# Depthwise convolution of q and k by 64x64 quarter-array matmuls over two channel blocks at once

## The edit

A C item now covers two channel blocks and 512 tokens. Each 128-row diagonal weight is replaced by 64-row by 64-column ones: for every tap there are four matmuls, one for each half of the input rows (`ih`) and each half of the output rows (`oh`), each 64x64 with 512 columns. The input half decides the PSUM bank, so a bank holds halves of both blocks; the biases are laid out to match. The matmul count of the convolution goes from 5 for each block to 20 for each pair. The diagonal weights of a head are built by two VectorE operations with broadcast operands where there were twenty. A pair waits until all former units are evicted. A head's 24 items (16 Q units, 8 pairs) are spread over the 32 steps: one in each step of pass 1, and one in each even step of pass 2, none in its odd steps. The loads of the weights `wqk` are moved to match.

```diff
--- before.py
+++ after.py
@@ -65,7 +65,9 @@
     p[:, P_MG:P_MG + 8] = np.asarray(inp["mlstm_norm_g"][0], np.float32).reshape(8, 128).T
     cw = np.asarray(inp["conv_qk_w"][0], np.float32)
     p[:, P_CW:P_CW + 80] = cw.reshape(5, 16, 128).transpose(2, 1, 0).reshape(128, 80)
-    p[:, P_CB:P_CB + 16] = np.asarray(inp["conv_qk_b"][0], np.float32).reshape(16, 128).T
+    cb = np.asarray(inp["conv_qk_b"][0], np.float32).reshape(8, 2, 2, 64)
+    slots = np.stack([cb[:, 0, 0], cb[:, 1, 0], cb[:, 1, 1], cb[:, 0, 1]], 1)
+    p[:, P_CB:P_CB + 16] = slots.reshape(16, 128).T
     bm = np.asarray(inp["b_merge"][0], np.float32)
     p[:, P_BM:P_BM + 16] = bm.reshape(2, 8, 128).transpose(2, 0, 1).reshape(128, 16)
     gb = np.zeros((2, 2, 4), np.float32)
@@ -100,17 +102,32 @@
     y_d = dt("y", [NSEQ, S, D], F32, "ExternalOutput")
 
 
-    units = []
-    for kind, ci in (("Q", 2), ("Q", 3), ("C", 2), ("Q", 0), ("C", 3), ("Q", 1), ("C", 0), ("C", 1)):
-        units += [(kind, ci, g) for g in range(NG)]
+    def both(kind, c0, g):
+        return [(kind, c0, g), (kind, c0 + 1, g)]
+
+    units = both("Q", 2, 0)
+    for g in range(1, NG):
+        units += both("Q", 2, g) + both("C", 2, g - 1)
+    units += both("Q", 0, 0) + both("C", 2, NG - 1)
+    for g in range(1, NG):
+        units += both("Q", 0, g)
+    for g in range(NG):
+        units += both("C", 0, g)
     unit_at = {u: k for k, u in enumerate(units)}
 
-    units0 = [("Q", ci, 0) for ci in (2, 3)]
+    starts = [k for k, u in enumerate(units) if u[0] == "Q" or u[1] % 2 == 0]
+    in_step = {}
+    for i, k in enumerate(starts):
+        in_step[i if i < NT else NT + 2 * (i - NT)] = (k,) if units[k][0] == "Q" else (k, k + 1)
+
+    units0 = both("Q", 2, 0)
     for g in range(1, NG):
-        units0 += [("Q", 2, g), ("Q", 3, g), ("C", 2, g - 1), ("C", 3, g - 1)]
-    units0 += [("C", ci, NG - 1) for ci in (2, 3)] + [("Q", ci, g) for ci in (0, 1) for g in range(NG)] + [("C", ci, g) for ci in (0, 1) for g in range(NG)]
+        units0 += both("Q", 2, g) + both("C", 2, g - 1)
+    units0 += both("C", 2, NG - 1) + [("Q", ci, g) for ci in (0, 1) for g in range(NG)]
+    for g in range(NG):
+        units0 += both("C", 0, g)
     unit0_at = {u: k for k, u in enumerate(units0)}
-    UNDER = {5: 1, 6: 1, 9: 1, 10: 1, 11: 1, 12: 1, 13: 1, 14: 1, 15: 1}
+    UNDER = {5: 1, 6: 1, 9: 1, 10: 1, 11: 2, 13: 1, 14: 1, 15: 2}
     K0 = sum(UNDER.values())
 
     def unit_of(H, k):
@@ -121,7 +138,8 @@
 
     slot_of = {2: 0, 3: 1, 0: 0, 1: 1}
     Q_LAST = unit_at[("Q", 1, NG - 1)] + 1
-    W_AT = (Q_LAST - NT + 1, Q_LAST - NT + 2)
+    K_LAST = unit_at[("Q", 3, NG - 1)] + 1
+    W_AT = (0, 2 * (starts.index(Q_LAST - 1) - NT) + 1)
 
     with contextlib.ExitStack() as es:
         def tile(stack, name, shape, ty=F32):
@@ -131,6 +149,7 @@
             stack.enter_context(nc.sbuf_tensor(name, [128, nbytes // 2], BF16))
 
         identb = tile(es, "identb", [128], BF16)
+        idenths = tile(es, "idenths", [64], BF16)
         identf = tile(es, "identf", [128])
         masks = tile(es, "masks", [2, 128])
         onesf = tile(es, "onesf", [128])
@@ -177,7 +196,7 @@
             tgs = tile(st, "tgs", [2, 256])
             junkh = tile(st, "junkh", [256], BF16)
             yb = tile(st, "yb", [2, 256], BF16)
-            diag = tile(st, "diag", [4, 5, 128], BF16)
+            diag = tile(st, "diag", [4, 5, 64], BF16)
 
         with contextlib.ExitStack() as st:
             pad(st, "padb0", 49312)
@@ -391,20 +410,29 @@
                     e.wait_ge(wk_ld, 16 * (H + 1))
                 if k == place(H, ("Q", 0, 0)):
                     e.wait_ge(wqk_ld, 16 * (H + 1))
-                if n >= 2:
-                    e.wait_ge(a_un, n - 1)
-                out = ps_unit[n % 2]
                 if kind == "Q":
+                    if n >= 2:
+                        e.wait_ge(a_un, n - 1)
+                    out = ps_unit[n % 2]
                     if H == 0:
                         e.wait_ge(a_xt, 2 * (g + 1))
                         e.wait_ge(v_xt, 2 * (g + 1))
                     mm(out, [(wqk[:, c, ci * 128:(ci + 1) * 128], xT[:, c, g * 512:(g + 1) * 512]) for c in range(8)]).then_inc(p_un, 1)
-                else:
+                elif ci % 2 == 0:
                     if k == place(H, ("C", 2, 0)):
                         e.wait_ge(v_dg, H + 1)
                         e.wait_ge(g_zero, H // NH + 1)
-                    e.wait_ge(a_un, H * NU + place(H, ("Q", ci, min(g + 1, NG - 1))) + 1)
-                    mm(out, [(diag[:, ci, j, :], qkpre[:, slot_of[ci], g * 512 + j:g * 512 + j + 512]) for j in range(5)]).then_inc(p_un, 1)
+                    e.wait_ge(a_un, n)
+                    e.wait_ge(a_un, H * NU + place(H, ("Q", ci + 1, min(g + 1, NG - 1))) + 1)
+                    for j in range(5):
+                        col = slice(g * 512 + j, g * 512 + j + 512)
+                        for oh in range(2):
+                            for ih in range(2):
+                                rows, s = slice(ih * 64, ih * 64 + 64), (oh + ih) % 2
+                                ins = e.matmul(ps_unit[ih][oh * 64:oh * 64 + 64, :], diag[rows, ci + s, j, :], qkpre[rows, s, col],
+                                               start=(j == 0), stop=(j == 4))
+                                if j == 4 and oh == 1:
+                                    ins.then_inc(p_un, 1)
 
             def y_slot(H, k):
                 t = k - 6
@@ -478,7 +506,8 @@
                         ins = e.transpose(out[:, j * 128:(j + 1) * 128], kt[:, 2 + j, tc_], identb[:, :])
                     ins.then_inc(p_kt, 1)
                     if h + 1 < NH:
-                        unit(H + 1, i)
+                        for k in in_step.get(i, ()):
+                            unit(H + 1, k)
                     else:
                         u_unit(sq, i)
                     if h > 0:
@@ -552,7 +581,8 @@
                         ins.then_inc(p_pp, 1)
                         scores(H, t + 1)
                     if h + 1 < NH:
-                        unit(H + 1, NT + t)
+                        for k in in_step.get(NT + t, ()):
+                            unit(H + 1, k)
                     else:
                         u_unit(sq, NT + t)
                     y_slot(H, t)
@@ -857,6 +889,7 @@
             e.memset(mhalf[:, :], -0.5)
             e.wait_ge(c_in[0], 16)
             e.tensor_copy(identb[:, :], cst[:, 0:128])
+            e.tensor_tensor(idenths[:, :], cst[:, 0:64], cst[:, 64:128], ALU.add)
             e.tensor_copy(identf[:, :], cst[:, 0:128])
             e.tensor_copy(masks[:, :, :], cst[:, 128:384].rearrange("p (a b) -> p a b", a=2))
             e.tensor_copy(onesf[:, :], cst[:, 384:512])
@@ -890,10 +923,10 @@
 
             def diagonals(H):
                 e.wait_ge(p_un, H * NU)
-                for ci in range(4):
-                    cg = (0 if ci < 2 else 8) + (H % NH) * 2 + ci % 2
-                    for j in range(5):
-                        ins = e.tensor_scalar(diag[:, ci, j, :], identb[:, :], par[:, P_CW + cg * 5 + j:P_CW + cg * 5 + j + 1], None, ALU.mult)
+                for c0 in (0, 2):
+                    at = P_CW + (4 * c0 + (H % NH) * 2) * 5
+                    ins = e.tensor_tensor(diag[:, c0:c0 + 2].rearrange("p a b m -> p (a b) m"), idenths[:, :].unsqueeze(1).broadcast_to([128, 10, 64]),
+                                          par[:, at:at + 10].unsqueeze(2).broadcast_to([128, 10, 64]), ALU.mult)
                 ins.then_inc(v_dg, 1)
 
             def gates(sq):
@@ -1030,7 +1063,7 @@
                             for k in range(2 * NT, NSL):
                                 y_evac(H - 1, k)
                                 y_tile(H - 1, k)
-                    if i == 2 and h + 1 < NH:
+                    if i == 1 and h + 1 < NH:
                         diagonals(H + 1)
                 n_states(H)
                 k_scale(H, True, 0)
@@ -1159,7 +1192,7 @@
 
             def load_wqk(H, half):
                 if H > 0:
-                    e.wait_ge(p_un, (H - 1) * NU + Q_LAST)
+                    e.wait_ge(p_un, (H - 1) * NU + (K_LAST if half == 0 else Q_LAST))
                 h = H % NH
                 if half == 0:
                     e.dma_start(out=wqk[:, :, 256:512], in_=rows(win_d, 3072 + h * 256, 256)).then_inc(wk_ld, 16)
@@ -1200,7 +1233,7 @@
                                         ALU.mult, ALU.mult).then_inc(g_cf, 1)
                     if t in W_AT and h < NH - 2:
                         load_wqk(H + 2, W_AT.index(t))
-                    if t == W_AT[0] and h == NH - 2:
+                    if t == W_AT[1] and h == NH - 2:
                         e.wait_ge(p_un, (H + 1) * NU + Q_LAST)
                         e.dma_start(out=wua[:, :, :], in_=rows(win_d, 0, 512)).then_inc(wua_ld, 16)
                     if h == NH - 1 and t in (4, 8, 12):
```

## What the kernel has to compute

```python
D_MODEL, BATCH, SEQ = 1024, 16, 2048
MLSTM_HEADS, HEAD_DIM, CONV_WIDTH, CHUNK = 4, 256, 5, 128

def centred_depthwise_conv(x, w, b):          # x: [B, S, C], w: [5, C]
    y = lax.conv_general_dilated(x, w[:, None, :], window_strides=(1,),
        padding=[(2, 2)], dimension_numbers=('NWC', 'WIO', 'NWC'), feature_group_count=C)
    return y + b

def hybrid_layer(x, ...):
    h = rms_norm(x, norm_pre_g)
    proj = einsum('bsd,de->bse', h, w_in)
    u_a, z_a, q, k, v, o, z_b, gates, g_a, g_b = split(proj)
    y_a = pooling branch(u_a) * silu(z_a)
    qk = silu(centred_depthwise_conv(concatenate([q, k], -1), conv_qk_w, conv_qk_b))
    q, k = split(qk, 2, axis=-1)
    # per head: chunkwise mLSTM, one scan forward and one backward, chunks of 128 tokens
    hb = mlstm_direction(q, k, v, i0, f0) + flip(mlstm_direction(flip(q), ...))
    y_b = head_norm(hb) * sigmoid(o) * silu(z_b)
    merged = sigmoid(g_a + b0) * (y_a @ w_proj_pool) + sigmoid(g_b + b1) * (y_b @ w_proj_mlstm)
    return x + rms_norm(merged @ w_out, norm_post_g)
```

## Where the time went without the edit

| | |
|---|---|
| time, median of 3 runs | 1857.53 us (1852.91 to 1858.64) |
| span of the profiled execution, slowest core | 1858.1 us |
| spans of the eight cores | 1844.5 to 1858.1 us |
| TensorE matmul busy | 1745.6 us, 94% of the span |
| VectorE busy | 903.5 us, 49% |
| ScalarE busy | 769.9 us, 41% |
| GpSimd busy | 466.8 us, 25% |
| TensorE on the chain that ended last | 82% of the span |

### Its profile

How to read it: one execution, slowest core, us unless ns; L and a number is a source line. 1 busy time by engine, 2 the same in 40 slices (tenths; PEclk the granted TensorE clock), 3 DMA queues, 4 the chain that set the end, 5 groups by cost and what they waited for, 6 DMA issues and landing times.

```text
span 1858.1 us, 34727 instructions; the slowest of 8 cores (1844.5 to 1858.1 us)
## 1 busy us (share of the span) xinstructions
PE 1745.6 (94%) x10290; PEld 929.8 (50%) x10290; DVE 903.5 (49%) x2421; ACT 769.9 (41%) x1656; POOL 466.8 (25%) x659
## 2 busy tenths in 40 slices
PE   4899999999999999998779999999999999999986
PEld 3445555656555444443333456556565554444432
DVE  5346757576574311113661676675756642111134
ACT  4555555555543211113444555555554432111122
POOL 3102213031232033323550031220302221332234
PEclk9999999999999999999999999999999999999999
DMA  8420301213112724425771111030130163433246
GB/s 193 94 35 1 47 13 24 32 21 53 23 25 28 87 23 46 46 23 125 237 227 16 21 25 24 13 47 13 24 47 13 24 67 48 46 34 35 23 136 226
DMA packets 142642, 106.20 MB, mean 57 GB/s; under 512 B 70144, under 2 KB 129664, under 8 KB 142464
## 3 DMA queue, kind: packets, MB, share of 16 engines
q0 software_dynamic: 127920, 51.42, 24.0%
q1 hardware_dynamic: 14544, 52.57, 8.9%
HBM read 138.62 MB, written 16.78 MB: 84 GB/s over the span
## 4 chain that ended last, share of the span: by engine, by line
PE 82%; DMA 5%; DVE 4%; issue 4%; POOL 2%; ACT 2%; SPq 0%; POOLq 0%; DVEq 0%; ACTq 0%
PE ps_u L363 33%; PE ps_b L363 22%; PE ps_n L363 12%; PE ps_p L363 6%; PE ps_s L363 5%; DMA xin<-x 3%; PE ps_y L363 3%; DVE yo L1111 1%; DVE diag L896 1%; DMA wv<-w_in 1%; PE ps_n L598 1%; PE ps_s L478 1%; PE ps_y L418 1%; POOL rso L1261 1%; POOL yo L1266 1%
## 5 line engine op out<-in xcount | busy, mean ns | idle before, releaser
L363 PE MATMUL ps_u<-xT,wqk 128*128 128x512 bf16 x1024 | 243.4, 384 | 10.6 <-ACT qkt L673 7.1
L363 PE MATMUL ps_b<-wog,xT 128*128 128x512 bf16 x1024 | 241.9, 379 | 0.0
L1242 POOL TENSOR_TENSOR mgT<-tA,tB 128x512 bf16<-128x512 f32 x64 | 80.8, 1263 | 324.8 <-DVE tB L1098 324.8
L1199 POOL TENSOR_SCALAR cbf<-cst,gx 128x512 bf16<-128x512 f32 x120 | 83.2, 694 | 308.2 <-DVE cst L966 282.5
L363 PE MATMUL ps_u<-qkpre,diag 128*128 128x512 bf16 x640 | 158.6, 381 | 1.6 <-ACT qkt L673 0.8
L363 PEld LDWEIGHTS ps_u<-xT,wqk 128*128 128x128 bf16 x1024 | 96.7, 99 | 110.9 <-issue 17.8
L363 PEld LDWEIGHTS ps_b<-wog,xT 128*128 128x128 bf16 x1024 | 96.8, 98 | 102.0
L698 ACT CAST qkpre<-ps_u 128x512 bf16<-128x512 f32 x128 | 75.0, 587 | 144.7 <-PE ps_u L363 144.7
L966 DVE SCALAR_TENSOR_TENSOR cst<-cst,gx,ps_p 128x512 f32<-128x512 f32 x168 | 125.6, 747 | 13.8 <-DVE ktok L1021 2.8
L1096 DVE SCALAR_TENSOR_TENSOR tA<-tA,ps_u 128x512 f32<-128x512 f32 x32 | 22.0, 689 | 184.6 <-ACT tA L673 184.6
L1021 DVE COPY ktok<-ps_s 128x256 bf16<-128x256 bf16 x128 | 37.2, 291 | 150.3 <-PE ps_s L478 149.2
(11 more groups left out here) (211 smaller groups left out, 3417.2 us busy)
## 6 DMA issues: line engine op xcount, KB each, us to landing
xin<-x SPq DMA_DIRECT2D x32, 512.0 KB, 7.9
xre<-x SPq DMA_DIRECT2D x32, 512.0 KB, 4.6
y<-yo SPq DMA_DIRECT2D x32, 512.0 KB, 3.0
wqk<-w_in POOLq DMA_DIRECT2D x16, 512.0 KB, 7.4
wog<-w_in POOLq DMA_DIRECT2D x16, 512.0 KB, 7.4
w<-w_in POOLq DMA_DIRECT2D x32, 256.0 KB, 5.4
wv<-w_in POOLq DMA_DIRECT2D x8, 512.0 KB, 5.6
wza<-w_in POOLq DMA_DIRECT2D x8, 512.0 KB, 5.7
```

What stands on the lines that cost most here:

```text
L363: ins = e.matmul(out, l, r, start=(i == 0), stop=(i == n - 1))
L1199: e.tensor_scalar(cbf[:, (t + 1) % 2, :, 0:256], cst32[:, m % 2, :, :], gxs(GS, 0, h, t + 1), 1.0, ALU.mult, ALU.mult).then_inc(g_cf, 1)
L1242: e.tensor_tensor(mgT[:, oc, g * 512:(g + 1) * 512], tA[:, k, :], tB[:, k, :], ALU.add).then_inc(g_mg, 1)
```

## Measured

New time over old: 1.0087, so slower.

The changed kernel took 1875.17 us, the kernel before 1857.53 us; the ratio is 1.0087 with a 95% interval of 1.0068 to 1.0106. It became slower by 0.9%, where 0.8% faster was forecast.

The account below looks back on a forecast made before the run. It took TensorE, 94% busy, as the limit: 4 us for each of six heads, 24 us, less 6 us of eviction waits and 5 us of array changes, some 13 to 15 us off, gave 1843 us, range 1818 to 1886.

Parts of the forecast that it names:

- the four quarter-array matmuls of a tap stream together: Convolution pairs: twenty quarter-array matmuls replace ten full ones of 2.2 to 2.5 us; no row showed whether four quarters stream together.
- about 70: Convolution on TensorE, whole kernel: about 70 us less to do, from 158.6 us held by 640 matmuls.
- The pace behind the forecast: Issue of quarter matmuls on TensorE: starts about 56 ns apart, as in 128-column transposes, so twenty take about 1.2 us.
- pass 1 keeps its length: Pass 1 of a head: twelve projections stay and four units are swapped for four pairs of the same length.
- loses 1 us by two diagonal builds in place of twenty: Pass 1 of a head: two diagonal builds for the 3.34 us of twenty free about 1 us.
- the units run back to back ahead of the first head cost 3 us in each sequence: Back-to-back units: a pair takes both banks, each eviction 689 ns, TensorE waits about 3 us in each of two sequences.
- most of the freed TensorE time in pass 2 would not reach the end: Pass 2: the numerator waits for the former hst, so emptied steps take about 3.5 us; pass 2 from 65.8 to 62.8 us.
- changes between full and quarter arrays cost 5 us: TensorE switching between full and quarter arrays: an allowance of 5 us against the gain.
- The forecast's own terms (24 - 6 - 5): Whole kernel: 24 us gained over six heads, less 6 us eviction waits and 5 us array changes; some 13 to 15 us off.
- The strongest way to the other side: Only two quarters stream at a time, pairs keep 2.2 us and lengthen eight steps per head: 1885 us; slower overall given 0.20.

## Afterwards

### Why the prediction was wrong

The main cause of the slower kernel: a pair of channel blocks fills two PSUM banks at once where a block filled one, and projections and convolutions had only these two banks. Around each sequence's first head too little other work stands between them, so TensorE stopped for evictions on ScalarE, and its clock fell. These stretches lost 24.3 us, more than the 9.3 us that the change won elsewhere. With the pairs put into two more banks there, the rest of the order as it was, the kernel took about 1839 us: 0.9889 (0.9868 to 0.9911) of the kernel before, where the changed kernel took 1.0087. TensorE's idle time in these stretches (the two ahead of pass 1 counted from their first gate matmul) fell by 22 us and its busy time, for the same matmuls at a higher clock, by 10 us. The idle time ahead of convolution matmuls was 1.6 us before, 27.3 us in the changed kernel and 15.5 us with the two more banks. With the new order and its waits kept but full-width matmuls in place of quarters, the kernel took 1924.0 us and had the same 27 us idle; so the quarters themselves are a gain, 49 us in that order.

The steps of the prediction, one by one:

- That the four quarter-array matmuls of a tap stream together, the assumption it called the main one: right. In the kernel with more banks, where each half of a pair has its own bank name, the timeline of TensorE shows four quarter matmuls starting within 0.01 us and the next four 0.2 us later:

```profile
114.52 0.37 PE L458 MATMUL ps_b<-qkpre,diag 64*64 64x512 bf16 x1 [0.44 <-ACT qkpre L756]
114.52 0.40 PE L458 MATMUL ps_y<-qkpre,diag 64*64 64x512 bf16 x1
114.53 0.40 PE L458 MATMUL ps_b<-qkpre,diag 64*64 64x512 bf16 x1
114.53 0.40 PE L458 MATMUL ps_y<-qkpre,diag 64*64 64x512 bf16 x1
114.73 0.37 PE L458 MATMUL ps_b<-qkpre,diag 64*64 64x512 bf16 x1
```

  A pair takes 1.27 us against 2.3 us for ten full matmuls. Busy time fell by 71.6 us, "about 70" was forecast. The pace behind the forecast, a start every 56 ns as in the transposes, is not the one seen: four start at once, and a group follows the other as one full matmul would.
- That pass 1 keeps its length, since four units of one block are swapped for four pairs as long, and loses 1 us by two diagonal builds in place of twenty: this is the step that failed. It was taken for all heads from TensorE's busy time, as if nothing but TensorE set a step. In the middle heads it holds (47.9 to 47.3 us). In the first head of each sequence a step is 2.1 us, there is no projection of v to cover the evictions, and each of four pairs costs 0.55 us ahead of it, for the projection evicted just before, and 0.66 us behind it, for the eviction of a bank; the first step took 4.85 us at half clock. Pass 1 there grew from 33.9 to 39.7 and from 33.7 to 40.4 us, 12.5 us in all, where 2 us less was forecast. With two more banks for the pairs it took 34.4 and 34.5 us. The diagonal builds themselves gave more than forecast there: in sequence 0 the step that waited behind the twenty took 4.13 us before, and the steps around the two take 2.26 and 2.15 us.
- That the units run back to back ahead of the first head cost 3 us in each sequence: the mechanism was seen, the term was half of what it measured, 5.6 and 6.2 us. It counted the evictions, not the exponential and two table loads ahead of one of them (a wait of 3.36 us), nor the clock: pairs of 2.35 us in place of 1.27 us, at a granted clock of 0.50. Half clock costs three pairs 3.2 us in sequence 0, one pair 1.1 us in sequence 1, and about 2 us at each start of pass 1, an estimate of 8 us from these times; the busy time that the two more banks gave back was 10 us.
- That most of the freed TensorE time in pass 2 would not reach the end, since an empty step has a floor: right in kind. The floor was sized at 3.5 us and measured 3.63 us in most empty steps and up to 3.98 us in a few, a step with a convolution unit took 3.8 to 3.92 us before in most cases, where 3.95 us was put in for all, and pass 2 went from 65.6 to 64.5 us where 62.8 us was forecast: 6.8 us in six heads for 18. The timeline of the changed kernel shows a full and an empty step of each kind:

```profile
160.16 0.27 PE L382 MATMUL ps_n<-vtok,sp 128*128 128x257 bf16 x1
...
163.79 0.27 PE L382 MATMUL ps_n<-vtok,sp 128*128 128x257 bf16 x1 [0.62 <-DVE hst L1096]
...
168.24 0.27 PE L382 MATMUL ps_n<-vtok,sp 128*128 128x257 bf16 x1
...
188.12 0.27 PE L382 MATMUL ps_n<-vtok,sp 128*128 128x257 bf16 x1 [0.62 <-DVE hst L1096]
...
189.20 1.27 PE L432 MATMUL ps_u<-qkpre,diag 64*64 64x512 bf16 x20
...
192.26 0.27 PE L382 MATMUL ps_n<-vtok,sp 128*128 128x257 bf16 x1
...
196.23 0.27 PE L382 MATMUL ps_n<-vtok,sp 128*128 128x257 bf16 x1 [0.96 <-DVE hst L1096]
```

  An empty step lasts 3.63 us, one with a projection 4.45 us, one with a pair 4.14 us, and the empty one after this pair 3.97 us, ended by `hst`. With the 24 items put in 24 steps in a row, the kernel took 1872.4 us and pass 2 64.6 us: the spread is not what limits it.
- That changes between full and quarter arrays cost 5 us: nearer 10 to 13, an estimate. In pass 2 the pair starts 0.20 us after the last scores matmul (189.00 to 189.20) where a block of full matmuls started 0.11 us after it (178.51 to 178.62), and what follows starts 1.21 us after the pair's start (190.41), where five groups 0.215 us apart would be 1.08 us: about 0.2 us a pair, for the 48 pairs in the steps or at most for all 64. It was in the sum as an allowance, and it lies inside the stretches given above.
- Together: 12.5 us in the first heads' pass 1 and 11.8 us ahead of them, less 6.8 us in pass 2 and 2.5 us in the middle heads' pass 1, is 15.0 of the 15.5 us between the two spans. The forecast's own terms (24 - 6 - 5) give 13 us off, of which it took 14.5.
- The strongest way to the other side was put on the quarters streaming two at a time (1885 us). The time did end on that side, inside the stated range, but for another reason: pairs take 1.27 us, so that the range reached to the measured time was luck.

The Trainium skill, TensorEngine Tiling (Array Packing), section PSUM Bottleneck, says that tiling speeds up TensorE and not the eviction of PSUM, which may become what limits. These runs bear it out where items stand close together: the two evictions of a pair take 1.27 us together, beside 1.27 us of matmuls, and the next pair starts 1.62 us after the matmuls end. The same page of the Trainium skill, section Key Properties, says that a change of tiling mode drains TensorE; the 0.2 us a pair above agrees with that.

### What to carry to other kernels

An operation made shorter on one engine is worth what the next engine and the buffers between them let through: before merging two outputs into one item, ask in every stage how long both banks stay taken, and read the shortest step of the program and not the mean one. Banks that are idle in one stage can carry the extra items there: here two of them turned 0.9% slower into 1.1% faster. And a wait on TensorE can cost more than its length, because the clock may fall for the work behind it: here about 10 us beside 22 us of waits.

### What the runs showed of the hardware

- Four 64x64 quarter matmuls with 512 columns each run side by side, in two banks: starts within 0.01 us of each other, the next four about 0.21 us later, the pace at which one full 128x128 matmul with 512 columns goes (1.89 us for eight).
- Entering and leaving the quarter form cost about 0.2 us together.
- In the run of pairs of the changed kernel the clock fell around a wait of 3.36 us, with one of 0.93 us shortly ahead: the pair before it took 1.27 us, the one behind it 2.35 us, and it stayed low over two waits of 1.62 us. In the kernel with two more banks it stayed at 1.00 over a single wait of 3.27 us between busy stretches at the same place. It was 0.50 still at the start of pass 1 of sequence 1 in the changed kernel (1037 to 1042 us). With full-width matmuls in the same order, pairs of 2.32 us and waits of 1.14, 2.68, 1.40 and 1.40 us, it was 0.90 over the run of pairs.
- Of the 42 empty steps of pass 2 between two numerators in the changed kernel, 36 lasted 3.62 or 3.63 us and six 3.81 to 3.98 us. In one of these, VectorE stood still for 0.42 us ahead of its state update, with nothing in the profile to end it. It is not the pair beside it: long steps stand in the same places of pass 2 with full-width matmuls, and also where the eight empty steps follow one another. What it is stays open.
